# A two-layer decoder step on one core: another interleaving of feed-forward units and mixing steps, cached keys requested later, and other places for low parts, convolution and constants

### Which function is being tuned?

```python
def _layer(h, p_l, lst, w, lb, pos, wbuf, prompt):
    u = _rmsnorm(h, w['norm1_g']) @ w['w_in']
    (a_x, a_g, b_q, b_k, b_v, c_q, c_f, c_i, c_g,
     d_q, d_k, d_v, d_o, d_i, d_f) = jnp.split(u, SPLIT_IDX, axis=-1)
    y_a, h_new, conv_new = _rglru(a_x, a_g, ...)      # causal conv of 4, gates, linear recurrence
    q = _rope(_rmsnorm(b_q, w['q_norm_g']), pos)
    k = _rope(_rmsnorm(b_k, w['k_norm_g']), pos)
    if prompt:
        y_b = _swa_prompt(q, k, v, w['attn_sinks'])   # window 128
    else:
        y_b, k_new, v_new = _swa_sample(q, k, v, kbuf, vbuf, w['attn_sinks'], pos)  # cached k, v
    y_c, s_new = _hgrn2(c_q, c_f, c_i, c_g, lb, s0, w['hgrn_norm_g'])
    y_d, c_new, n_new, m_new = _mlstm(d_q, d_k, d_v, d_o, d_i, d_f, ...)
    h = h + jnp.concatenate([y_a, y_b, y_c, y_d], axis=-1) @ w['w_out']
    f = _rmsnorm(h, w['norm2_g']) @ w['w_up']
    h = h + jnp.square(jax.nn.relu(f)) @ w['w_down']
    h = h + jax.nn.sigmoid(h @ w['w_ple_gate']) * (p_l @ w['w_ple_proj'])
    return h, (...)
```

### What was edited?

`blend` no longer walks against a fixed amount of dense work per unit of weight that counts the mixer's own projections too. The new `spread` adds `share` times the step's weight to what is due, ahead of the step and not behind it, and caps what was given at one unit above what is due, so that projections that come in a run stop counting against later steps. `blend` finds the share by bisection so that the feed-forward units left over are worth the same 3. Four steps get weights of their own. The cached keys and values are requested (`kvload`) between the second and third rotation and no longer behind the first rotary step, and `do0`, `do1` and `mprep` move into the mLSTM chunks. Half of the convolution of q = 1 moves from beside the output projection into the mixer. The low parts of the output weights of q = 0 are made by VectorE, not GpSimd. The constants step `lam` comes later, and two weight splits are made earlier, in the opening.

```diff
--- before.py
+++ after.py
@@ -67,7 +67,8 @@
 AUX = ('xin', 'sq', 'pdma', 'resid', 'pload', 'pend', 'ys', 'kvload', 'load', 'lam')
 NO_PE = ('rows', 'conv', 'lru', 'ropeE', 'hprep', 'hE', 'hQ', 'soft', 'supd', 'sout', 'gfin', 'mprep', 'send')
 WEIGHT = dict(rows=0.7, conv=1.0, gate=0.5, lru=1.0, rope=0.7, ropeE=0.7, rot=1.0, vt=0.6, attn=1.6, hprep=1.0, hE=1.2, hQ=0.8,
-              hP=1.3, mc=1.0, mden=1.0, gnorm=0.8, load=0.0, xin=0.3)
+              hP=1.3, mc=1.0, mden=1.0, gnorm=0.8, load=0.0, xin=0.3,
+              mprep=0.0, send=0.3, sout=0.5, supd=0.8)
 
 
 def take(q, *names):
@@ -85,15 +86,16 @@
         o += [('norm1', q)] + take(q, 'ax0') if b else take(q, 'ax0') + [('norm1', q)]
         o += [('rows', q, 0)] + take(q, 'ax1', *(() if b or q else ('ag0', 'ag1'))) + [('rows', q, 1)]
     if ahead:
-        o += [('gate', q, g, j) for g in range(2) for j in range(2)] + [('lru', q, 0), ('lru', q, 1)]
+        o += [('conv', q, 1, 0), ('gate', q, 0, 0), ('conv', q, 1, 1), ('gate', q, 1, 0), ('gate', q, 0, 1), ('gate', q, 1, 1)]
+        o += [('lru', q, 0), ('lru', q, 1)]
     else:
         o += [('conv', q, j, n) for j in range(2) for n in range(2)] + [('rows', q, 2), ('gate', q, 0, 0), ('gate', q, 0, 1)]
         o += (take(q, 'ag0') if q else []) + [('rows', q, 3), ('gate', q, 1, 0), ('gate', q, 1, 1), ('rows', q, 4)]
         o += (take(q, 'ag1') if q else []) + [('rows', q, 5), ('lru', q, 0), ('rows', q, 6), ('lru', q, 1), ('rowsT', q)]
     o += take(q, 'q0', 'q1', 'k', 'bv') + [('lru', q, 2), ('lru', q, 3), ('lru', q, 4)] if ahead else \
         [('lru', q, 2)] + take(q, 'q0') + [('lru', q, 3)] + take(q, 'q1') + [('lru', q, 4)] + take(q, 'k')
-    o += [('rope', q, 0)] + ([('kvload', q)] if b else []) + [('rope', q, 1), ('rope', q, 2)] + ([] if ahead else take(q, 'bv'))
-    o += [('ropeE', q, 0), ('ropeE', q, 1), ('rot', q, 0), ('vt', q, 0), ('rot', q, 1), ('rot', q, 2)]
+    o += [('rope', q, 0), ('rope', q, 1), ('rope', q, 2)] + ([] if ahead else take(q, 'bv'))
+    o += [('ropeE', q, 0), ('ropeE', q, 1), ('rot', q, 0), ('vt', q, 0), ('rot', q, 1)] + ([('kvload', q)] if b else []) + [('rot', q, 2)]
     o += [('attn', q, c) for c in range(NC + 2)]
     o += take(q, 'ci0', 'ci1', 'cf0', 'cf1') if ahead else []
     o += [('sattn', q, 0), ('soft', q, 0), ('soft', q, 1), ('sattn', q, 1), ('sattn', q, 2)] if b else []
@@ -112,10 +114,12 @@
         o += [('gfin', q, 1)] + take(q, 'do0', 'do1') + [('vt', q, 3), ('vt', q, 4)]
     else:
         o += take(q, 'cg0') + [('gnorm', q, 0)] + take(q, 'cg1', 'dv0') + [('gfin', q, 0)] + take(q, 'dv1')
-        o += [('gfin', q, 1), ('vt', q, 3), ('vt', q, 4)] + take(q, 'dq0', 'dq1', 'dk0', 'dk1', 'do0', 'do1')
-    o += [('mprep', q)] if b else []
+        o += [('gfin', q, 1), ('vt', q, 3), ('vt', q, 4)] + take(q, 'dq0', 'dq1', 'dk0', 'dk1') + (take(q, 'do0', 'do1') if q == 0 else [])
+    o += [('mprep', q)] if ahead else []
     o += [('mc', q, 0, 0), ('mc', q, 0, 1)]
     for c in range(NC):
+        o += take(q, f'do{c}') if c < 2 and q > 1 else []
+        o += [('mprep', q)] if c == 2 and q == 3 else []
         o += ([('mc', q, c + 1, 0)] if c + 1 < NC else []) + [('mden', q, c)] + ([('mc', q, c + 1, 1)] if c + 1 < NC else [])
     o += [('msamp', q, 0), ('supd', q, 2), ('supd', q, 3), ('msamp', q, 1), ('sout', q, 2), ('sout', q, 3),
           ('send', q)] if b else []
@@ -140,10 +144,8 @@
     return 0.0 if x[0] not in DENSE else 0.5 if x[0] in ('down', 'ahead') else 1.0
 
 
-def blend(mix, ff, spare):
-
-    total = sum(WEIGHT.get(x[0], 1.0) for x in mix if x[0] not in DENSE)
-    time = sum(dense_time(x) for x in mix + ff) - spare
+def spread(mix, ff, share):
+
     out, due, given, ff = [], 0.0, 0.0, list(ff)
     for x in mix:
         if x[0] in DENSE:
@@ -152,12 +154,25 @@
                 out.append(ff.pop(0))
             given += dense_time(x)
         else:
+            due += share * WEIGHT.get(x[0], 1.0)
+            given = min(given, due + 1.0)
             while ff and (given < due or ff[0][0] not in DENSE):
                 given += dense_time(ff[0])
                 out.append(ff.pop(0))
-            due += time * WEIGHT.get(x[0], 1.0) / total
         out.append(x)
-    return out + ff
+    return out + ff, sum(dense_time(x) for x in ff)
+
+
+def blend(mix, ff, spare):
+
+    low, high = 0.0, 4.0
+    for _ in range(40):
+        share = (low + high) / 2
+        if spread(mix, ff, share)[1] > spare:
+            low = share
+        else:
+            high = share
+    return spread(mix, ff, low)[0]
 
 
 AFTER = {('rows', 1): 2, ('hdiag',): 2, ('conv', 1, 1): 2, ('gate', 0, 1): 1, ('gate', 1, 1): 1, ('rows', 5): 2, ('lru', 1): 2,
@@ -169,18 +184,19 @@
 
 
 BESIDE = [[('load', 1, 'gates'), ('load', 1, 'ax0'), ('load', 1, 'ax1')], [('rows', 1, 0), ('conv', 1, 0, 0)],
-          [('rows', 1, 1), ('conv', 1, 0, 1)], [('rows', 1, 2), ('conv', 1, 1, 0)], [('rows', 1, 3), ('conv', 1, 1, 1)],
-          [('rows', 1, 4)], [('rows', 1, 5)], [('rows', 1, 6)]]
+          [('rows', 1, 1), ('conv', 1, 0, 1)], [('rows', 1, 2)], [('rows', 1, 3)], [('rows', 1, 4)], [('rows', 1, 5)], [('rows', 1, 6)]]
 
 
 def _order():
     first = mixer(0)
     n, m = first.index(('job', 0, 'ax1')), first.index(('rows', 0, 1))
     o = [('xin', 0, k) for k in range(KT)] + first[:n] + [('xin', 1, k) for k in range(KT // 2)] + first[n:n + 1]
-    o += [('xin', 1, k) for k in range(KT // 2, KT)] + first[n + 1:m] + [('norm1', 1), ('lam', 0)]
+    o += [('xin', 1, k) for k in range(KT // 2, KT)] + first[n + 1:m] + [('norm1', 1)]
     early = [('ahead', 1, name, t) for name in WIN for t in range(2)]
     for x in first[m:]:
         o.append(x)
+        if x == ('gate', 0, 0, 1):
+            o.append(('lam', 0))
         for i in range(AFTER.get(x[:1] + x[2:], 0)):
             o.append(early.pop(0))
     o += [('ys', 0, k) for k in range(KT)] + early
@@ -291,7 +307,7 @@
 
 def _low_parts():
 
-    by_pool = {JOBS[x][0] for x in JOBS if x[0] == 'wout'}
+    by_pool = {JOBS[x][0] for x in JOBS if x[0] == 'wout' and x[1]}
     for q in (2, 3):
         first = JOBS[('job', q, 'gates')][0]
         by_pool |= set(range(first + 2, first + 5))
@@ -1143,6 +1159,8 @@
             def xin(x):
                 q, k = x[1:]
                 tok = TOKENS[q]
+                if q and k in (0, 4):
+                    split_hi(5 + k // 4)
                 act.wait_ge((xb_ld if q else x_ld)[k // 2], 16)
                 src = (x_b if q else res)[:, k, 0:tok]
                 if q:
@@ -1750,6 +1768,8 @@
             def xin(x):
                 q, k = x[1:]
                 tok = TOKENS[q]
+                if q and k in (1, 5):
+                    split_lo(5 + k // 4)
                 if q and k:
                     add_square(x, nrm2, tok)
                 operand_lo(q, 0, k, (x_b if q else res)[:, k, 0:tok])
```

### What did one profiled run look like?

How to read it: one execution, slowest core, us unless ns; L and a number is a source line. 1 busy time by engine, 2 the same in 40 slices (tenths; PEclk the granted TensorE clock), 3 DMA queues, 4 the chain that set the end, 5 groups by cost and what they waited for, 6 DMA issues and landing times.

```text
span 2950.7 us, 44352 instructions
## 1 busy us (share of the span) xinstructions
PE 2810.9 (95%) x18264; PEld 2482.4 (84%) x18264; DVE 1567.8 (53%) x2702; ACT 1120.0 (38%) x1732; POOL 518.2 (18%) x506
## 2 busy tenths in 40 slices
PE   7989998899989999999999999999999999999999
PEld 6879876677777898889988988768889879999999
DVE  6647455556546655545544555555654553443444
ACT  6442345343343443343332435333333243322232
POOL 0004031013301430112200332000330033111011
PEclk9999999999999999999998999999999899999999
DMA  4322222232232422222221342222222134222332
GB/s 164 113 74 89 84 85 87 79 115 86 72 103 82 150 93 79 87 72 86 80 86 58 94 136 86 93 67 93 93 80 81 65 98 154 90 91 93 94 97 91
DMA packets 85721, 274.26 MB, mean 93 GB/s; under 512 B 9994, under 2 KB 10762, under 8 KB 85520
## 3 DMA queue, kind: packets, MB, share of 16 engines
q1 hardware_dynamic: 71312, 243.23, 26.4%
q10 hardware_dynamic: 14208, 28.18, 2.6%
HBM read 251.31 MB, written 20.06 MB: 92 GB/s over the span
## 4 chain that ended last, share of the span: by engine, by line
PE 77%; DVE 7%; ACT 4%; issue 2%; POOL 1%; ACTq 1%; DMA 0%; POOLq 0%; DVEq 0%; SPq 0%
PE pj L678 23%; PE pj L680 23%; PE pj L679 23%; PE pm L947 2%; DVE w_lo L1701 1%; PE pm L762 1%; DVE sl L1705 1%; ACTq L1248 1%; PE pm L1044 1%; ACT w_hi L1104 1%; DVE res L1705 0%; ACT sl L1302 0%; DVE wide L2137 0%; PE pm L856 0%; DVE relu L2320 0%
## 5 line engine op out<-in xcount | busy, mean ns | idle before, releaser
L678 PE MATMUL pj<-m_hi,w_hi 128*128 128x260 f32 (+1 forms) x2320 | 747.9, 322 | 13.5 <-DVE w_lo L1701 8.9
L679 PE MATMUL pj<-m_lo,w_hi 128*128 128x260 f32 (+1 forms) x2320 | 732.3, 316 | 0.0
L680 PE MATMUL pj<-m_hi,w_lo 128*128 128x260 f32 (+1 forms) x2320 | 732.3, 316 | 0.0
L678 PE MATMUL pj<-hid,w_hi 128*128 128x260 f32 (+1 forms) x1920 | 630.2, 328 | 20.5 <-DVE res L1705 7.3
L680 PE MATMUL pj<-hid,w_lo 128*128 128x260 f32 (+1 forms) x1920 | 620.1, 323 | 0.0
L1104 ACT ACTIVATE w_hi<-w_raw 128x1024 fp32r<-128x1024 f32 x428 | 447.8, 1051 | 381.7 <-PE pj L680 358.7
L1701 DVE TENSOR_TENSOR w_lo<-w_raw,w_hi 128x1024 fp32r<-128x1024 f32 x390 | 494.9, 1271 | 52.2 <-ACT w_hi L1104 52.1
L679 PE MATMUL pj<-hid,w_hi 128*128 128x260 f32 (+1 forms) x1536 | 494.6, 322 | 0.0
L678 PEld LDWEIGHTS pj<-m_hi,w_hi 128*128 128x128 f32 x2320 | 441.5, 190 | 51.2 <-DVE w_lo L1701 11.8
L679 PEld LDWEIGHTS pj<-m_lo,w_hi 128*128 128x128 f32 x2320 | 441.0, 190 | 32.0 <-issue 3.6
L680 PEld LDWEIGHTS pj<-m_hi,w_lo 128*128 128x128 f32 x2320 | 441.1, 190 | 29.0
(11 more groups left out here) (324 smaller groups left out, 3263.4 us busy)
## 6 DMA issues: line engine op xcount, KB each, us to landing
w_raw<-in_w SPq DMA_DIRECT2D x428, 512.0 KB, 3.5
out_e<-stage SPq DMA_DIRECT2D x23, 260.0 KB, 3.1
sl<-out_e SPq DMA_DIRECT2D x23, 260.0 KB, 4.0
out_y<-res ACTq DMA_DIRECT2D x16, 260.0 KB, 4.5
out_y<-res ACTq DMA_DIRECT2D x16, 256.0 KB, 4.5
x_b<-in_x SPq DMA_DIRECT2D x4, 520.0 KB, 13.7
res<-in_x ACTq DMA_DIRECT2D x8, 260.0 KB, 4.6
res<-out_y ACTq DMA_DIRECT2D x8, 260.0 KB, 4.7
```

The lines of the kernel that those rows point to most:

```text
L678: pe.matmul(out, wh, hi[:, k, c0:c1], start=(k == 0), stop=False)
L679: pe.matmul(out, wh, lo[:, k, c0:c1], start=False, stop=False)
L680: last = pe.matmul(out, wl, hi[:, k, c0:c1], start=False, stop=(k == n - 1))
```

### What were the times without the change?

| | before |
|---|---|
| median of 3 runs | 2954.93 us (2953.14 to 2968.19) |
| profiled execution | 2952.48 us, span 2950.7 us |
| TensorE matmul busy | 2810.9 us, 95% of the span |
| TensorE weight load busy | 2482.4 us, 84% |
| VectorE busy | 1567.8 us, 53% |
| ScalarE busy | 1120.0 us, 38% |
| GpSimd busy | 518.2 us, 18% |
| mean granted TensorE clock | 0.975 |

### What happened to the run time?

Faster: a run takes 1.3% less time than it did.

| | before | after |
|---|---|---|
| median | 2958.82 us (4 runs, 2953.14 to 2968.19) | 2919.11 us (4 runs, 2913.54 to 2923.06) |
| ratio | | 0.9868, 95% interval 0.9846 to 0.9891 |
| span of the profiled execution | 2950.7 us | 2917.9 us |
| TensorE matmul busy | 2810.9 us | 2798.8 us |
| TensorE without a matmul (span less busy) | 139.8 us | 119.1 us |

The change makes the kernel faster by 40 us, 1.3%. The two profiled executions lie 32.8 us apart; of these, 20.7 us are time in which TensorE had nothing to compute, and 12.1 us are matmul time: the same 18264 matmuls took less, as more of them ran at the full clock.

The account below looks back on a forecast made before the run. The prediction took TensorE to bound the kernel, with 140 us of idle time and the low-clock stretches behind pauses winnable. It summed 15 - 3 + 3 + 4 + 4 = 23 us won, giving 2932 us, range 2908 to 2958.

Parts of the forecast that it names:

- The bound: Whole kernel: TensorE matmuls busy 2810.9 of 2950.7 us; only 140 us idle and low-clock stretches behind pauses can be won.
- the price of the clock: Rotary steps, where TensorE's clock was 0.75 and 0.87: an estimated 3 us won.
- The request: Cached keys and values, requested behind the rotary steps: 15 us won, 3 us given back at held key and value stores.
- The low parts on VectorE: Low parts of the output weights, costing 5.7 us on GpSimd, should cost little on VectorE: 4 us won.
- The spread, the opening and the convolution: Feed-forward units move from the HGRN2 stretch to steps following projection runs; with opening and convolution 4 us net, wide margin.
- The way to the other side: HGRN2 and mLSTM chains, thinned, wait 2 to 3 us at some dozen chunks; ScalarE's hold reappears; 2975 us, chance 0.14.

### Why was the prediction right in its outcome and wrong in its sizes?

The prediction was 2932 us, 23 us less than the 2955 us that it started from, with a range of 2908 to 2958 us. Measured were 2919.1 us, 40 us less than the 2958.8 us of before beside it: faster, inside the range, nearly twice the gain. The main cause of the outcome is the new spread of the feed-forward units. Put alone into the kernel before, it gave 2926.1 us, 29 us less; the moved request alone gave 11 us, the moved convolution and low parts 12 us, and the two projections moved into the mLSTM chunks (do0 and do1) took 18 us back (without that move, and with mprep back in its old place, the changed kernel takes 2901.4 us).

- **The bound: right; the price of the clock, 3 us: too small.** "Only its 140 us of idle time, and the stretches in which its clock falls behind such a pause, can be won" held: between the two profiled executions, 20.7 us of idle time and 12.1 us of matmul time were won. The sum priced the clock only at the rotary steps. In the mLSTM chunks of the third part of the kernel before, a pause of 2.4 us was followed by 17.1 us at a clock of 0.50 in which TensorE was busy all the time, and in the fourth part one of 2.2 us by 17.1 us more. That is 8.6 us of full speed each, and with the spread alone neither is there.
- **The request, counted as 15 us of waits, 3 us of clock and 3 us given back: right mechanism, about a third too large.** The rotary-table DMA, held for 9.2 us of ScalarE's time in each layer, takes 0.6 us, and TensorE's wait for the rotary square behind it fell from 8.8 to 2.2 us in the first layer. But moving it alone was worth 11 us, and putting it back cost 12 us. At the new place the key and value stores were held, as foreseen, for 1.7 and 2.3 us in the first layer of the changed kernel. With the request alone moved, the attention steps of the first layer ran at a clock of 0.89 for 0.96 and took 5.7 us longer; that the request causes this is not shown, as stretches that are alike differed by up to 6.7 us between kernels. With the load of the values cut into 112 and 15 partitions at its old place, with nothing to give back, the gain was 19 us; the prediction counted 18 us before its deduction.
- **The low parts on VectorE, counted as 4 us: about right.** They gave 3 us, with an interval that reaches no change.
- **The spread, the opening and the convolution, counted together as 4 us: the step that failed.** The direction was named rightly: units left the HGRN2 stretch, which TensorE kept busy in full before and after, for steps behind runs of projections. The size was not: the spread alone gave 29 us, and the convolution, by difference, 9 us (12 us with the low parts), so 38 us where 4 us were counted. The opening was not run by itself. The prediction gave no working for the 4 us and looked at the busy time of the stretch that the units leave, not at the clock of the one that they go to: the mLSTM chunks of the third part had 2.4 us of idle time in 66.5 us, but a granted clock of 0.87, 66.5 x 0.13 = 8.6 us of full speed lost. With the spread the clock there is 0.98, on 144 more matmuls.
- **The moved projections (do0 and do1, with the step mprep) were left out of the sum.** They cost 18 us. The old rule let the run of projections ahead of the mLSTM chunks count against them, so that the chunks opened with 18.9 us without a dense unit; moving two projections in fills that hole, and so does the new rule. With both, the stretch that holds the mixer of the third part takes 705.2 us (705.3 us before the change), and without the move 693.9 us. So the total came into the range in part by luck: one miss of some 34 us to the good side and one of 18 us to the other, in terms that the prediction had at 4 us and at nothing.
- **The way to the other side, waits in the thinned HGRN2 and mLSTM chains: did not come in HGRN2, came in small part in the mLSTM of the last mixer.** HGRN2 of the third part has 190.6 us for 207.9 us and no idle time in either. The mLSTM chunks of the fourth part idle for 8.5 us and not 2.7 us in the changed kernel, and for 5.1 us with the spread alone, and as much with the projections put back. So 2.4 us of these waits come with the new spread and 3.4 us with the moved projections.

The Trainium skill, in "TensorE: Matmul & The Clock Gate", section "What's actually happening", says that the half clock is the default state and that activity releases it. The trace agrees as far as dense work goes: 260-column matmuls of 0.42 us at a clock of 0.50 became ones of 0.28 us after dense work had resumed. It differs for small matmuls, and the measurement decides: 13.7 us of them without a gap did not release it. The section "HAM oscillation" of that page ties the loss to idle gaps between matmuls. The trace agrees for the fall, which came 0.4 us behind a pause of 2.4 us; the pause alone doesn't give the length of the loss, 17.1 us there and 3.4 us behind a pause of 2.7 us amid dense matmuls.

The Trainium skill, in "DMA: Bandwidth & Descriptors", section "Why a DMA increments its semaphore by 16 and not by 1", says that a DMA that ScalarE issues is split over the largest number of DMA engines, at most 16, that divides the slowest dimension of both sides, here the partitions: 16 for 128, one for 127. The runs agree: with 127 partitions the packets went one after another and the DMA behind landed in 25.7 us; with 112 and 15, 16 packets were under way at a time and it landed in under 5 us.

What stays open: how much of the 18 us of the moved projections is due to do0 and do1 and how much to mprep, and how much of the convolution's 9 us is the order of the gates; what the opening is worth; and whether the pause or the small matmuls behind it weigh more in the holes of the mLSTM chunks. The four new weights of steps went with the spread in every run. Computed from the kernel's own list, and not timed: with the old weights the new rule still puts filler at the start of the mLSTM chunks; without its cap (the line that limits `given`), seven and eight mLSTM steps open them with no dense unit, as before the change. In the sum of single effects, -29 - 11 - 12 + 18 = -34 us stand beside -40 us measured; each has an interval of some 4 to 8 us to either side.

### What carries over to other kernels?

Read the granted clock of each stage beside TensorE's idle time, and price filler by both: here a pause of 2.4 us, followed by small matmuls alone, cost 8.6 us more in clock. When a run of dense work precedes such a stage, a rule that spreads filler against a running total can starve the stage; look in the list for steps without a dense unit, and cap what the run may count. Two edits that fill the same hole must be timed together and apart: here the moved projections cost 18 us beside the new rule and looked helpful beside the old one; taking only one part away from the whole would have named the wrong cause.

### What did the runs show of the hardware?

- One load of 127 partitions (508 KB) on ScalarE's queue moved in packets of 4 KB one after another, 0.16 us each, and the DMA that was issued 4 us later took 9.2 us to issue and about 26 us to land; cut into 112 and 15 partitions, 0.6 us and under 5 us.
- The granted clock was 1.00 up to a pause of TensorE of 2.4 us, then 0.50 for 17.1 us in which TensorE was busy throughout: 13.7 us of matmuls of 65 to 130 columns mostly, then dense ones of 260 columns, amid which it was full again. Behind a pause of 2.7 us with dense matmuls on both sides it was low for 3.4 us only. A 260-column matmul took 0.42 us at a clock of 0.50 (1.2 GHz) and 0.28 us at 1.00 (2.4 GHz).
